# A top-4-of-32 expert stage in plain fp32: weights multiplied without halves, from six buffers of two megabytes

## The chip, the cores and the metric

One NeuronCore of one Trainium2 chip runs the whole program; the seven others idle. The metric is the device time of one execution in microseconds (us). Engines are named as in the profile: PE is TensorE (PEld its weight loads), DVE is VectorE, ACT is ScalarE, POOL is GpSimd, SP is SyncE, which here only issues transfers.

## The reference

A decoder block with one layer, 512 tokens, 1024 channels, all in float32. The first sublayer mixes tokens (a state space branch and a sparse attention branch); the change doesn't touch it. The second sublayer is this one, for each token over its 4 best of 32 experts:

```python
def expert_block(args):
    e, toks, g = args
    xb = jnp.take(xt, toks, axis=0, mode='clip')
    hdn = xb @ w_up[e] + b_up[e]                 # 1024 -> 2048
    h_gate, h_lin = jnp.split(hdn, 2, axis=-1)
    h_gate = jnp.minimum(h_gate, SWIGLU_LIMIT)
    h_lin = jnp.clip(h_lin, -SWIGLU_LIMIT, SWIGLU_LIMIT)
    act = (h_lin + 1.0) * (h_gate * jax.nn.sigmoid(SWIGLU_ALPHA * h_gate))
    y = act @ w_down[e] + b_down[e]              # 1024 -> 1024
    return y * g[:, None].astype(y.dtype)
```

The outputs are added up by token, and a layer norm of 2^0.25 h plus that sum ends the program. Each expert has 8 MB of w_up and 4 MB of w_down; all 32 are used.

## The kernel before, in words

The program has a front (layer norm, the combined projection, both mixers, the output projection, the router) and then the **expert stage**, which is most of the time. Each engine has a program of its own, in an order written out by hand, and they meet in semaphores; no scheduler moves anything.

**Blocks and turns.** Tokens are worked on in blocks of 96 rows (`BLK`), each with one expert. With these inputs there are 32 blocks, one for each expert. A *turn* of the loop (`blk(i)` on PE, ACT, DVE and POOL, and the loop on SP) does the up products of block i+1 and then the down products of block i. A turn -1 ahead of the loop does the ups of block 0, and the downs of block 31 follow it. `final` is the number of turns in the loop, 31.

**Parts.** Weights come in 12 parts a turn (`PARTS`), 8 for up and 4 for down, of 128 partitions x 2048 numbers (1 MB), into six buffers `raw`. Up part p is rows 128p to 128p+127 of w_up, a row in each partition; down part p is 256 rows of w_down, two neighbouring rows in each partition. SP issues them (`up`, `down`, lines 446 and 451). It refills a buffer when DVE has split what was in it (`s_lo`).

**Halves.** A product of full precision is put together from three reduced ones (fp32r). For each part ACT copies the weights to fp32r (`hi`, line 838, the upper half) and DVE subtracts that from the weights (`lo`, line 1205, the lower half); there are four pairs of buffers for halves, `w_hi` and `w_lo`, freed by PE (`s_cu`). The token block and the activations are split in the same way after their transposes: `T_hi` on ACT (line 896) and `T_lo` on DVE (line 1316). `product` on PE then does upper x upper, lower x upper and upper x lower (lines 1778, 1779, 1780), each 128 x 96 stationary (tokens) and 128 x 512 moving (weights). A turn has 32 such triples for up (8 parts x 4 banks of PSUM) and 16 for down (4 parts x 2 rows of a partition x 2 banks).

**What else PE does in a turn.** Four bias products in bf16 open it (line 1786, `up_part` with p == 0). `T4` (line 1764) does four transposes at a time: the activations of block i after up parts 0 and 1, the gathered tokens of block i+2 after up parts 6 and 7. Ahead of the loop are `gated_biases` (line 1757, plain fp32), which begin the sums with the down biases, and `first_rows` (line 1727, plain fp32), which gather block 0 by products with marks.

**The others.** ACT does the sigmoids (`sigm`, line 914) and the scaled copy of the output (`y_back`, line 945), DVE the clipping and gating (`swiglu`, lines 1323, 1327, 1332) and the token and row numbers, POOL the indirect transfers: tokens in (line 597), gates in (605), outputs added to `sum_rows` in HBM (613). After the last block PE adds its output to the sums (lines 1856 and 1861) and the last layer norm follows.

The front uses plain fp32 products too, for example line 1571, gate tiles of 8 products 128 x 512, 16 tiles.

Of the kernel before, what the change touches and what calls it, by code (L numbers as in the profile page):

```python
# [25 lines left out]
P = 128  # L26
# [17 lines left out]
PARTS = 12  # L44
PART = 2048
NRAW, NSPLIT = 6, 4
AHEAD = 8
# [38 lines left out]
def build(nc, a, out):  # L86
# [14 lines left out]
    with ExitStack() as ctx:  # L101
# [134 lines left out]

        split_at = [(at_ring, 4 * PART * (NRAW + 2 * r)) for r in range(NSPLIT - 1)] + [(at_scr, 0)]
        w_hi = [over(f"w_hi{r}", [P, PART], F32R, *where) for r, where in enumerate(split_at)]
        w_lo = [over(f"w_lo{r}", [P, PART], F32R, where[0], where[1] + 4 * PART) for r, where in enumerate(split_at)]
        x_hi, x_lo = (over(f"x_{q}", [P, KD, BLK], F32R, at_u, 4096 * r) for r, q in enumerate(("hi", "lo")))  # L240
        a_hi, a_lo = (over(f"a_{q}", [P, KD, BLK], F32R, at_v, 4096 * r) for r, q in enumerate(("hi", "lo")))
# [57 lines left out]
        s_tr, s_thi, s_tlo = sem("moe_transposed"), sem("transposed_upper"), sem("transposed_lower")  # L299
        s_raw = [sem(f"part_loaded{i}") for i in range(NRAW)]  # L300
        s_hi, s_lo = sem("upper_parts_ready"), sem("part_split")
# [78 lines left out]
        def hi_of(c):  # L380

            return w_hi[(AHEAD + c) % NSPLIT]

        def lo_of(c):

            return w_lo[(AHEAD + c) % NSPLIT]

# [5 lines left out]
        def _(sp):  # L393
# [49 lines left out]
            def up(t, c, e, p):  # L443

                src = a["w_up"][0, bass.ds(e, 1), P * p:P * p + P, :].rearrange("o p n -> p (o n)")
                sp.dma_start(raw_of(c), src).then_inc(s_raw[(AHEAD + c) % NRAW], 16)

            def down(t, c, e, p):

                src = a["w_down"][0, bass.ds(e, 1), 2 * P * p:2 * P * p + 2 * P, :].rearrange("o (p k) n -> p (o k n)", k=2)  # L450
                sp.dma_start(raw_of(c), src).then_inc(s_raw[(AHEAD + c) % NRAW], 16)
# [3 lines left out]
            for p in range(8):  # L455
                if p >= NRAW:
                    sp.wait_ge(s_lo, p - NRAW + 1)
                up(-1, p + 4, 0, p)

            sp.wait_ge(s_scat, 16 * TT * TOPK)  # L460
            sp.dma_start(slots[:, 0:NE], first_list.rearrange("(p b) o -> p (b o)", p=BLK)).then_inc(s_slots, 16)
            sp.wait_ge(s_tab, 1)
            final = sp.value_load(etab_i[0:1, NB:NB + 1], min_val=NE - 1, max_val=NB - 2)

            sp.wait_ge(s_tr, 2)

            with sp.Fori(0, final) as i:
                now = sp.value_load(etab_i[0:1, bass.ds(i, 1)], min_val=0, max_val=NE - 1)
                later = sp.value_load(etab_i[0:1, bass.ds(i + 1, 1)], min_val=0, max_val=NE - 1)
# [7 lines left out]
            for c in range(4):  # L477
                sp.wait_ge(s_lo, part_no(final, c) - NRAW + 1)
                down(final, c, now, c)
# [13 lines left out]
        def _(pool):  # L493
# [124 lines left out]
            for t in range(TT):  # L618
                write_first(t)
            pool.wait_ge(s_h1row, 16 * TT)  # L620
# [5 lines left out]
            final = pool.value_load(etab_i[0:1, NB:NB + 1], min_val=NE - 1, max_val=NB - 2)  # L626
# [31 lines left out]
        def _(act):  # L658
# [174 lines left out]
            def hi(t, c):  # L833

                act.wait_ge(s_raw[(AHEAD + c) % NRAW], (t * 2 + (AHEAD + c) // NRAW) * 16 + 16)
                if not (isinstance(t, int) and part_no(t, c) < NSPLIT):
                    act.wait_ge(s_cu, part_no(t, c) - NSPLIT + 1)
                s.activation(hi_of(c)[:, :], raw_of(c), ACT.Copy).then_inc(s_hi, 1)  # L838


# [48 lines left out]
            hi(-1, 4)  # L889
            gate_exps(3)  # L890
            hi(-1, 5)

            def T_hi(dst, half, job, bank):
# [3 lines left out]
                             ACT.Copy).then_inc(s_thi, 1)  # L897

            for half in range(2):
                T_hi(x_hi, half, half, 2 + half)  # L900
# [3 lines left out]
            hi(-1, 6)  # L904
# [11 lines left out]
            for c in range(7, 15):  # L916
                hi(-1, c)
            sigm(-1, 11)
            hi(-1, 15)
            for half in range(2):  # L920
                T_hi(x_hi, half, 2 + half, 6 + half)
# [28 lines left out]
            final = act.value_load(etab_i[0:1, NB:NB + 1], min_val=NE - 1, max_val=NB - 2)  # L950
            with act.Fori(0, final) as i:
                blk(i)
            for half in range(2):
                T_hi(a_hi, half, final * 4 + 4 + half, 6 + half)
            y_back(final, 3)
# [929 lines left out]
```

## Time and profile before

| | |
|---|---|
| Time of three runs | 1738.66, 1738.14, 1737.85 us; median 1738.14 |
| Span of the profiled execution | 1738.5 us; the record gives no other time for it |
| TensorE busy | 1668.7 us, 96% of the span |
| VectorE busy | 1502.9 us, 86% |
| ScalarE busy | 1062.2 us, 61% |
| GpSimd busy | 466.9 us, 27% |
| HBM read | 454.15 MB |
| Weight loads in the expert stage | 256 up and 128 down, 1024 KB each |

Busy times of different engines overlap. Matmuls are pipelined, and the time of one in the records (some 0.39 us in the expert stage) includes its way through the array; the distance from one start to the next says what it costs. A group that names a line gives the line of the kernel before.

### The profile page before, as it was taken

The page shows a single profiled execution, that of the slowest core. Times are in us where ns is not written, and L with a number is a line of the kernel's source. Part 1 is how long each engine was busy: PE and PEld are TensorE (multiplying, and loading weights), DVE is VectorE, ACT ScalarE, POOL GpSimd, SP SyncE. Part 2 cuts the span into 40 slices and gives each one's busy share as a digit, 9 for nine tenths or more (in the row PEclk, how much of TensorE's full clock was granted, in tenths as well). Part 3 has the DMA queues.
Part 4 walks back from the last instruction along what each step waited for, and adds up shares of the span by engine and source line. Part 5 has one row for each costly group of instructions (what it writes and reads, how often), then busy time and mean ns, then how long its engine had stood idle before and what let it go on. Part 6 is the DMA issues. An engine that isn't in the chain of part 4 may idle for free.

```text
span 1738.5 us, 22182 instructions
## 1 busy us (share of the span) xinstructions
PE 1668.7 (96%) x7129; PEld 1088.9 (63%) x7129; DVE 1502.9 (86%) x1689; ACT 1062.2 (61%) x1015; POOL 466.9 (27%) x298
## 2 busy tenths in 40 slices
PE   4999999999998999999999999999999999999996
PEld 2333344466576577777777777777777777777763
DVE  5999886656667899999999999999999999999995
ACT  4323212266444577777777777777777777777771
POOL 4864200074533021122222121212222121211210
PEclk9998999999998999999999999999999999999997
DMA  5111113110407999999999999999999999999973
GB/s 174 49 52 49 49 49 121 49 69 30 142 37 263 375 353 361 361 364 376 366 368 362 372 377 355 370 357 376 368 363 360 373 376 365 365 361 377 378 277 106
DMA packets 91902, 464.76 MB, mean 267 GB/s; under 512 B 21290, under 2 KB 21406, under 8 KB 42617
## 3 DMA queue, kind: packets, MB, share of 16 engines
q1 hardware_dynamic: 80240, 441.67, 66.7%
q0 software_dynamic: 9776, 18.41, 4.3%
q10 hardware_dynamic: 1848, 4.24, 0.7%
q8 instruction: 17, 0.28, 0.1%
q14 instruction: 21, 0.16, 0.0%
HBM read 454.15 MB, written 18.53 MB: 272 GB/s over the span
## 4 chain that ended last, share of the span: by engine, by line
PE 83%; DVE 12%; issue 2%; ACT 1%; DMA 1%; POOL 1%; ACTq 0%; DVEq 0%; POOLq 0%
PE ps L1778 19%; PE ps L1780 19%; PE ps L1779 19%; PE ps L1571 6%; PE ps L1764 3%; DVE w_lo L1205 2%; PE ps L1498 2%; PE ps L1479 2%; PE ps L1493 2%; PE ps L1786 2%; PE ps L1487 1%; PE ps L1680 1%; PE ps L1681 1%; PE ps L1682 1%; DVE scr L1065 1%
## 5 line engine op out<-in xcount | busy, mean ns | idle before, releaser
L1205 DVE TENSOR_TENSOR w_lo<-raw,w_hi 128x2048 fp32r<-128x2048 f32 x384 | 873.7, 2288 | 73.1 <-ACT w_hi L838 71.9
L838 ACT ACTIVATE w_hi<-raw 128x2048 fp32r<-128x2048 f32 x384 | 737.0, 1919 | 239.1 <-PE ps L1780 237.8
L1778 PE MATMUL ps<-w_hi,x_hi 128*96 128x512 f32 x1024 | 414.1, 404 | 0.0
L1780 PE MATMUL ps<-w_lo,x_hi 128*96 128x512 f32 x1024 | 403.0, 394 | 0.0
L1779 PE MATMUL ps<-w_hi,x_lo 128*96 128x512 f32 x1024 | 402.2, 393 | 0.0
L1778 PEld LDWEIGHTS ps<-w_hi,x_hi 128*96 128x96 f32 x1024 | 168.2, 164 | 67.0 <-issue 2.0
L1778 PE MATMUL ps<-w_hi,a_hi 128*96 128x512 f32 x512 | 204.7, 400 | 5.7 <-DVE a_lo L1316 5.7
L1780 PEld LDWEIGHTS ps<-w_lo,x_hi 128*96 128x96 f32 x1024 | 165.3, 161 | 70.8
L1779 PEld LDWEIGHTS ps<-w_hi,x_lo 128*96 128x96 f32 x1024 | 165.9, 162 | 63.9
L605 POOL DMA_INDIRECT gate_now<-gate_rows,row_now x32 | 79.8, 2495 | 455.0 <-DVE tok_out L1346 439.9
L1779 PE MATMUL ps<-w_hi,a_lo 128*96 128x512 f32 x512 | 201.9, 394 | 0.0
L1780 PE MATMUL ps<-w_lo,a_hi 128*96 128x512 f32 x512 | 201.8, 394 | 0.0
L613 POOL DMA_INDIRECT sum_rows<-far,tok_out x31 | 77.1, 2488 | 335.8 <-ACT far L945 335.8
L1498 PE MATMUL ps<-ring 128*128 128x512 f32 x256 | 118.6, 622 | 2.9 <-ACT ring L687 2.0
L1571 PE MATMUL ps<-ring 128*128 128x512 f32 x256 | 111.5, 595 | 0.0
L1778 PEld LDWEIGHTS ps<-w_hi,a_hi 128*96 128x96 f32 x512 | 83.1, 162 | 39.4 <-issue 5.8
L1780 PEld LDWEIGHTS ps<-w_lo,a_hi 128*96 128x96 f32 x512 | 83.1, 162 | 36.5
L1779 PEld LDWEIGHTS ps<-w_hi,a_lo 128*96 128x96 f32 x512 | 83.3, 163 | 33.6
L1498 PEld LDWEIGHTS ps<-ring 128*128 128x128 f32 x256 | 50.2, 200 | 71.3 <-issue 69.0
L597 POOL DMA_INDIRECT scr<-h_rows,tok_now x32 | 70.0, 2189 | 83.6 <-DVE tok_now L1340 74.0
L1571 PEld LDWEIGHTS ps<-ring 128*128 128x128 f32 x256 | 48.1, 190 | 61.6 <-issue 61.3
L945 ACT ACTIVATE far<-ps,gate_now 96x512 f32<-96x512 f32 x64 | 40.3, 678 | 43.5 <-PE ps L1780 43.5
(325 smaller groups left out, 2002.5 us busy)
## 6 DMA issues: line engine op xcount, KB each, us to landing
raw<-in_w_up SPq DMA_DIRECT2D x256, 1024.0 KB, 8.2
raw<-in_w_down SPq DMA_DIRECT2D x128, 1024.0 KB, 10.6
ring<-in_w_in SPq DMA_DIRECT2D x9, 2048.0 KB, 7.8
ring<-in_w_glu SPq DMA_DIRECT2D x4, 1024.0 KB, 6.2
ring<-in_w_o SPq DMA_DIRECT2D x2, 2048.0 KB, 11.7
h<-in_x SPq DMA_DIRECT2D x4, 512.0 KB, 5.6
ring<-in_w_attn_proj SPq DMA_DIRECT2D x1, 2048.0 KB, 8.1
h_rows<-h ACTq DMA_DIRECT2D x4, 512.0 KB
```

The costliest lines, as they stand in the source:

```text
L597: g.indirect_dma_start(xg[:, :], None, h1_rows, bass.IndirectOffsetOnAxis(ap=tok_now[:, 0:1], axis=0), bounds_check=last_tok, oob_is_err=F ...
L605: g.indirect_dma_start(gate_now[:, :], None, gate_rows, bass.IndirectOffsetOnAxis(ap=row_now[:, 0:1], axis=0), bounds_check=last_row, oob_ ...
L613: g.indirect_dma_start(sum_rows, bass.IndirectOffsetOnAxis(ap=tok_out[:, 0:1], axis=0), ysb.rearrange("p a b -> p (a b)"), None, bounds_ch ...
L838: s.activation(hi_of(c)[:, :], raw_of(c), ACT.Copy).then_inc(s_hi, 1)
L945: s.activation(ysb[:, r, :], ps[4 + r][0:BLK, :], ACT.Copy, scale=gate_now[:, 0:1]).then_inc(s_ysb, 1)
L1205: d.tensor_tensor(lo_of(c)[:, :], raw_of(c), hi_of(c)[:, :], ALU.subtract).then_inc(s_lo, 1)
L1498: ins = mm(o[:, :], w[:, k, c:c + P], hT[:, k, :], start=k == 0, stop=k == KD - 1)
L1571: ins = mm(ps[n % 2][:, :], gate_weights(g)[:, k, :], hT[:, k, :], start=k == 0, stop=k == KD - 1)
L1764: ins = tr(ps[bank][:, BLK * k:BLK * k + BLK], cols(k), ident[0:BLK, 0:BLK])
L1778: mm(o, xh, hi_of(c)[:, col], start=start, stop=False)
L1779: mm(o, xl, hi_of(c)[:, col], start=False, stop=False)
L1780: return mm(o, xh, lo_of(c)[:, col], start=False, stop=stop)
```

## The change

The halves are gone. PE multiplies the fp32 weights as they were loaded with fp32 tokens (`xT`, `aT`), one product where there were three. Nothing is split, so `hi`, `lo`, `T_hi` and `T_lo` go; a copy on ACT, `keep_T`, stays for the transposes. The six buffers have 4096 numbers in each partition (2 MB), and a turn has 6 parts, 4 up and 2 down. An up part is 256 rows, two neighbouring rows in each partition, a down part 512 rows, four in each: 16 KB in one run. So that channels meet their weights, the transposes take every second column of the tokens and every fourth of the activations (`every`). PE waits for the load itself (`part_in`), and SP refills a buffer when PE has done with the part (`s_cu`). SP issues the loads of turn 0 before it reads the table of blocks; the list of tokens is read by POOL instead of SP; the table holds the number of further blocks, to which each engine adds 31.

```diff
-PARTS = 12
-PART = 2048
-NRAW, NSPLIT = 6, 4
-AHEAD = 8
+PARTS, UPS = 6, 4
+PART = 4096
+NRAW = 6
+AHEAD = 4
...
-        x_hi, x_lo = (over(f"x_{q}", [P, KD, BLK], F32R, at_u, 4096 * r) for r, q in enumerate(("hi", "lo")))
-        a_hi, a_lo = (over(f"a_{q}", [P, KD, BLK], F32R, at_v, 4096 * r) for r, q in enumerate(("hi", "lo")))
+        xT, aT = over("x_T", [P, KD, BLK], F32, at_u), over("a_T", [P, KD, BLK], F32, at_v)
...
             def up(t, c, e, p):
 
-                src = a["w_up"][0, bass.ds(e, 1), P * p:P * p + P, :].rearrange("o p n -> p (o n)")
+                src = a["w_up"][0, bass.ds(e, 1), 2 * P * p:2 * P * p + 2 * P, :].rearrange("o (p k) n -> p (o k n)", k=2)
...
                 for c in range(PARTS):
-                    sp.wait_ge(s_lo, part_no(i, c) - NRAW + 1)
-                    if c < 8:
-                        up(i, c, later, c)
+                    sp.wait_ge(s_cu, i * PARTS + (part_no(1, c) - NRAW + 1))
+                    if c < UPS:
+                        up(i + 1, c, later, c)
                     else:
-                        down(i, c, now, c - 8)
+                        down(i + 1, c, now, c - UPS)
...
             def blk(i):
 
-                hi(i, 4)
-                T_hi(a_hi, 0, i * 4 + 4, 6)
-                hi(i, 5)
-                T_hi(a_hi, 1, i * 4 + 5, 7)
-                for c in range(6, 11):
-                    hi(i, c)
-                sigm(i, 7)
-                hi(i, 11)
                 for half in range(2):
-                    T_hi(x_hi, half, i * 4 + 6 + half, 6 + half)
-                for c in range(12, 15):
-                    hi(i, c)
-                y_back(i, 11)
-                hi(i, 15)
+                    keep_T(aT, half, i * 4 + 4 + half, 6 + half)
+                sigm(i, UPS - 1)
+                for half in range(2):
+                    keep_T(xT, half, i * 4 + 6 + half, 6 + half)
+                y_back(i, PARTS - 1)
...
             def blk(i):
 
                 next_token(i + 2)
-                lo(i, 4)
...
                 next_row(i)
-                lo(i, 10)
-                swiglu(i, 7)
...
+                swiglu(i, UPS - 1)
                 pick_expert(i + 2)
...
             def a_cols(half):
 
-                return lambda k: act_s[:, half, 2 * P * (k // 2) + k % 2:2 * P * (k // 2) + 2 * P:2]
-
-            def product(o, xh, xl, c, w, stop, start=False):
-
-                col = slice(w, w + 512)
-                mm(o, xh, hi_of(c)[:, col], start=start, stop=False)
-                mm(o, xl, hi_of(c)[:, col], start=False, stop=False)
-                return mm(o, xh, lo_of(c)[:, col], start=False, stop=stop)
+                return lambda k: act_s[:, half, every(4, 512 * half, 4 * half + k)]
+
+            def part_in(t, c):
+
+                pe.wait_ge(s_raw[(AHEAD + c) % NRAW], (t + (AHEAD + c) // NRAW) * 16 + 16)
...
-                pe.wait_ge(s_lo, part_no(t, c) + 1)
-                for n in range(4):
-                    ins = product(ps[n][0:BLK, :], x_hi[:, p, :], x_lo[:, p, :], c, 512 * n, p == KD - 1)
+                part_in(t, c)
+                for kk in (2 * p, 2 * p + 1):
+                    for n in range(4):
+                        w = 2 * DFF * (kk % 2) + 512 * n
+                        ins = mm(ps[n][0:BLK, :], xT[:, kk, :], raw_of(c)[:, w:w + 512], start=False, stop=kk == KD - 1)
                 ins.then_inc(s_cu, 1)
```

The order of instructions on PE, in the loop, from the bias products that open a turn: w_hi, w_lo are the halves of the weights, x_hi and x_lo those of the tokens, ident is the identity of the transposes, far holds the activations. Before:

```order
L1786 MATMUL ps<-bias,pick 96x512 [waits pick_ready]
L1786 MATMUL ps<-bias,pick 96x512 x3
...
L1778 MATMUL ps<-w_hi_60,x_hi 96x512 [waits part_split]
L1779 MATMUL ps<-w_hi_60,x_lo 96x512
L1780 MATMUL ps<-w_lo_64,x_hi 96x512
...
L1764 MATMUL ps<-ident,far 128x96 [waits transposed_lower]
L1764 MATMUL ps<-ident,far 128x96 x3
```

The changed kernel at the same place (its line 1716 is the bias product, 1721 the up product, 1697 the transpose):

```order
L1716 MATMUL ps<-bias,pick 96x512 [waits pick_ready]
L1716 MATMUL ps<-bias,pick 96x512 x3
...
L1721 MATMUL ps<-raw,x_T 96x512 [waits part_loaded4]
L1721 MATMUL ps<-raw,x_T 96x512 x7
...
L1697 MATMUL ps<-ident,far 128x96 [waits transposed_kept]
L1697 MATMUL ps<-ident,far 128x96 x3
...
L1721 MATMUL ps<-raw,x_T 96x512 [waits part_loaded5]
L1721 MATMUL ps<-raw,x_T 96x512 x7
```

Where a part had four triples behind a wait for DVE's split there are now eight plain products behind a wait for the load; the first transposes stand behind 8 products instead of 12 matmuls. In a turn 48 triples become 48 products.

The last instructions of the expert stage on PE, after the loop: y_ready is given by ACT's scaled copy. Before, and then changed:

```order
L1778 MATMUL ps<-w_hi_63,a_hi 96x512
L1779 MATMUL ps<-w_hi_63,a_lo 96x512
L1780 MATMUL ps<-w_lo_67,a_hi 96x512
L1856 MATMUL ps<-h,ident 128x512 [waits y_loaded0]
```

```order
L1733 MATMUL ps<-raw,a_T 96x512 [waits part_loaded4]
L1733 MATMUL ps<-raw,a_T 96x512 x7
L1733 MATMUL ps<-raw,a_T 96x512 [waits part_loaded5]
L1733 MATMUL ps<-raw,a_T 96x512 x7
L1788 MATMUL ps<-h,ident 128x512 [waits y_loaded0]
```

The 16 down products of the last block stay 16, as two parts of eight; what follows them is the same.

## Rows read from the trace of the kernel before

**Rows 1.** The page, part 4: the chain that ended last, by engine.
```profile
PE 83%; DVE 12%; issue 2%; ACT 1%; DMA 1%; POOL 1%; ACTq 0%; DVEq 0%; POOLq 0%
```

**Rows 2.** Windows: stretch, its length, busy us by engine, granted clock, DMA share, GB/s.
```profile
560.00:577.00 17.00, 17.00 (x72) 11.06 (x72) 16.97 (x15) 9.97 (x6) 2.74 (x4) 1.00 0.93 356
580.00:584.00 4.00, 0.00 (x0) 0.00 (x0) 4.00 (x9) 1.55 (x3) 0.00 (x0) 0.58 1.02 432
800.00:1000.00 200.00, 200.00 (x922) 141.99 (x921) 184.77 (x148) 148.06 (x112) 46.03 (x22) 1.00 0.99 368
```

**Rows 3.** Timeline of PE: start, us until the last ends, instruction, idle time before it.
```profile
546.65 1.94 PE L1786 MATMUL ps<-bias,pick 96*96 96x512 bf16 x4 [0.60 <-DVE x_lo L1316]
584.17 1.94 PE L1786 MATMUL ps<-bias,pick 96*96 96x512 bf16 x4 [4.24 <-DVE x_lo L1316]
621.45 1.03 PE L1786 MATMUL ps<-bias,pick 96*96 96x512 bf16 x4
...
1656.09 1.03 PE L1786 MATMUL ps<-bias,pick 96*96 96x512 bf16 x4
1691.75 1.08 PE L1764 MATMUL ps<-ident,far 96*128 96x96 f32 x8
1698.49 0.74 PE L1778 MATMUL ps<-w_hi,a_hi 128*96 128x512 f32 x1 [5.66 <-DVE a_lo L1316]
...
1711.99 1.88 PE L1856 MATMUL ps<-h,ident 128*128 128x512 f32 x4
```

**Rows 4.** Timeline of PE: 46 starts of split down products apart.
```profile
1003.46 0.39 PE L1779 MATMUL ps<-w_hi,a_lo 128*96 128x512 f32 x1
...
1014.10 0.39 PE L1780 MATMUL ps<-w_lo,a_hi 128*96 128x512 f32 x1
```

**Rows 5.** The page, part 5: busy us, mean ns of one, idle before.
```profile
L1205 DVE TENSOR_TENSOR w_lo<-raw,w_hi 128x2048 fp32r<-128x2048 f32 x384 | 873.7, 2288 | 73.1 <-ACT w_hi L838 71.9
```

**Rows 6.** Line 1571: its group, and two of its weight loads, 18 steps apart.
```profile
L1571 PE MATMUL ps<-ring 128*128 128x512 f32 x256 | 111.5, 595 | 0.0
...
304.25 0.19 PEld L1571 LDWEIGHTS ps<-ring 128*128 128x128 f32 x1 [0.24 <-issue]
...
311.97 0.19 PEld L1571 LDWEIGHTS ps<-ring 128*128 128x128 f32 x1 [0.24 <-issue]
```

**Rows 7.** Timeline of PEld: two weight loads of the gated biases.
```profile
567.42 0.18 PEld L1757 LDWEIGHTS ps<-scr 32*128 32x128 f32 x1 [0.24 <-issue]
567.85 0.18 PEld L1757 LDWEIGHTS ps<-scr 32*128 32x128 f32 x1 [0.24 <-issue]
```

**Rows 8.** Timeline of PE around the gated biases of the third 128 tokens.
```profile
566.56 0.40 PE L1780 MATMUL ps<-w_lo,x_hi 128*96 128x512 f32 x1
566.89 1.98 PE L1757 MATMUL ps<-scr 32*128 32x512 f32 x4
568.80 0.48 PE L1778 MATMUL ps<-w_hi,x_hi 128*96 128x512 f32 x1
569.11 0.40 PE L1779 MATMUL ps<-w_hi,x_lo 128*96 128x512 f32 x1
```

**Rows 9.** Lines, shapes apart, PEld: transposes of activations and of tokens.
```profile
L1764 PEld LDWEIGHTS ps<-ident,far 96*128 96x128 f32 x256 | 40.3, 207 | 6.9
L1764 PEld LDWEIGHTS ps<-ident,scr 96*128 96x128 f32 x256 | 28.6, 140 | 11.1 <-issue 0.8
```

**Rows 10.** Timelines of DVE and ACT: end of the first SwiGLU; ahead of the last products.
```profile
581.81 1.28 DVE L1332 SCALAR_TENSOR_TENSOR far<-qiT 96x512 f32<-96x512 f32 x2
...
1691.95 1.26 ACT L945 ACTIVATE far<-ps,gate_now 96x512 f32<-96x512 f32 x2 [0.89 <-PE ps L1780]
...
1694.91 0.86 ACT L896 ACTIVATE a_hi<-ps 128x384 fp32r<-128x384 f32 x2
```

More of the change, by code:

```diff
@@ L465, in _ @@
[L465 to L469, printed above, removed]
+            for p in range(UPS):
+                up(-1, p + PARTS - UPS, 0, p)
+            for c in range(PARTS):
+                if part_no(0, c) >= NRAW:
+                    sp.wait_ge(s_cu, part_no(0, c) - NRAW + 1)
+                if c < UPS:
+                    up(0, c, 1, c)
+                else:
+                    down(0, c, 0, c - UPS)
@@ L470, in _ @@
+            sp.wait_ge(s_tab, 1)
+            final = sp.snap(sp.value_load(etab_i[0:1, NB:NB + 1], min_val=0, max_val=BTAIL - 1) + (NE - 1))
+            turns_left = sp.snap(final - 1)
+            with sp.Fori(0, turns_left) as i:
+                now = sp.value_load(etab_i[0:1, bass.ds(i + 1, 1)], min_val=0, max_val=NE - 1)
+                later = sp.value_load(etab_i[0:1, bass.ds(i + 2, 1)], min_val=0, max_val=NE - 1)
                 for c in range(PARTS):
-                    sp.wait_ge(s_lo, part_no(i, c) - NRAW + 1)
@@ L1311, in sums @@
                                            bank[:, :], ALU.mult, ALU.add).then_inc(s_gbf, 1)
-            def T_lo(dst, upper, half, job, bank):
-                dve.wait_ge(s_thi, job + 1)
-                four = lambda x: x[:, 4 * half:4 * half + 4, :].rearrange("p k t -> p (k t)")
-                d.tensor_tensor(four(dst), ps[bank][:, 0:4 * BLK], four(upper), ALU.subtract).then_inc(s_tlo, 1)
             def swiglu(t, c):
@@ L1410, in _ @@
                 assert step.n == PER
-            for half in range(2):
-                T_lo(a_lo, a_hi, half, final * 4 + 4 + half, 6 + half)
             next_row(final)
@@ L1720, in _, with every @@
                     route_lg(t - 1)
+            def every(step, rows, kk):
+                return slice(P * step * (kk // step) + kk % step - rows, P * step * (kk // step) + P * step - rows, step)
             def first_rows(t):
@@ L1725, in first_rows @@
                     for k in range(4):
[L1726 to L1727 removed]
+                        ins = mm(ps[2 + half][:, BLK * k:BLK * k + BLK], h[:, t, every(2, 0, 4 * half + k)], in_first[:, t, :],
                                  start=False,
@@ L1795, in down_part @@
                     pe.wait_ge(s_ysb, t * 2 + 1)
-                pe.wait_ge(s_lo, part_no(t, c) + 1)
-                for k in range(2):
+                part_in(t, c)
+                for k in range(4):
                     for r in range(2):
-                        kk = 2 * p + k
-                        ins = product(ps[4 + r][0:BLK, :], a_hi[:, kk, :], a_lo[:, kk, :], c, DFF * k + 512 * r,
-                                      kk == KD - 1, start=kk == 0)
+                        kk = 4 * p + k
+                        w = DFF * k + 512 * r
+                        ins = mm(ps[4 + r][0:BLK, :], aT[:, kk, :], raw_of(c)[:, w:w + 512], start=kk == 0,
+                                 stop=kk == KD - 1)
                 ins.then_inc(s_cu, 1)
@@ L1806, in blk @@
                 pe.wait_ge(s_act, i * 2 + 2)
-                pe.wait_ge(s_tlo, i * 4 + 4)
+                pe.wait_ge(s_tk, i * 4 + 4)
                 pe.wait_ge(s_b3, i + 2)
-                for c in range(8):
+                for c in range(UPS):
                     up_part(i, c, c)
@@ L1829, in _ @@
                     gated_biases(1)
-                if p == 4:
+                if p == 2:
                     pe.wait_ge(s_gbf, 2)
                     gated_biases(2)
-                if p == 6:
-                    pe.wait_ge(s_gbf, 4)
-                    pe.wait_ge(s_gat, 16)
-                if p >= 6:
-                    T4(x_cols(p - 6), p - 4, p)
+            pe.wait_ge(s_gbf, 4)
+            pe.wait_ge(s_gat, 16)
+            for half in range(2):
+                T4(x_cols(half), 2 + half, 6 + half)
             pe.wait_ge(s_gbf, 6)
@@ L1846, in _ @@
                 T4(a_cols(half), final * 4 + 4 + half, 6 + half)
-            pe.wait_ge(s_tlo, final * 4 + 6)
-            for c in range(4):
+            pe.wait_ge(s_tk, final * 4 + 6)
+            for c in range(PARTS - UPS):
                 down_part(final, c, c)
```

125 lines of the change are left out of this document (36 added, 89 removed).

## The prediction

> **What bounds the kernel now.** I read the chain of waits by engine first: TensorE holds 83% of it [rows 1]. The windows say where: in the middle of the expert stage TensorE is busy 200.00 of 200 us, at full granted clock, while the DMA engines are busy 0.99 of the time at 368 GB/s [rows 2]. So two resources are nearly full, and the question is which one sets the pace. The timeline of the bias products, which open each turn, decides it: turn 1 opens at 621.45, turn 30 at 1656.09, 29 turns of 35.68 us, and turn 30 is over at 1691.75, 35.66 us later [rows 3]. Inside a turn there is no gap: from the start at 1003.46 to that at 1014.10 there are 46 steps from one split matmul to the next, 0.2313 us each [rows 4]. A turn has 48 products (32 up, 16 down) of 3 matmuls, 144 x 0.2313 = 33.3 us; the other 2.4 us are 16 transposes in four groups, and four bias products. TensorE sets the pace, DMA stands just behind it. VectorE's 384 subtractions for the lower halves, 873.7 us in all [rows 5], and ScalarE's copies are hidden under TensorE, so that taking them away gives nothing by itself.
>
> **The price of a plain fp32 product.** The kernel already has such products in its front: line 1571 multiplies plain fp32 tiles, 128x512 moving. The table of lines counts 256 matmul records there, while the order of the program has 16 tiles of 8 matmuls, 128: two records for one product [rows 6]. Their weight loads start at 304.25 and 311.97, 18 steps apart: 0.4289 us a record [rows 6]. One product is therefore 0.858 us against 3 x 0.2313 = 0.694 us for the split one: **1.24 times as long, not shorter**. The line 1757 products, plain fp32 too, run among the weight loads (DMA busy 0.93 [rows 2]) and step from 567.42 to 567.85, 0.43 us [rows 7]: I add nothing for loads beside them. A record's pace follows the 512 moving columns, so I take it for 96 stationary columns as for the 128 of the rows.
>
> The Trainium skill (FP8 and Floating Point Precision, TensorE Precision Notes) says that true fp32 makes four passes, high and low half of either operand with each other. Two records of 0.4289 us agree with that, and the split code is the same product without low times low. Another page of the Trainium skill (Perfetto Trace Analysis, Engine Utilization) puts fp32 at half of the array's output rate; read as the whole price of a product, one record of 0.4289 us, it speaks for the first rival below.
>
> **A turn after the change.** Products: 48 x 2 x 0.4289 = 41.2 us. Transposes and bias products stay, 2.4 us. Two costs are new:
> - Leaving and entering plain fp32. At line 1757 four records, with a split matmul before and one after, take 2.55 us (566.56 to 569.11), against 4 x 0.429 + 2 x 0.231 = 2.18: 0.37 us for going in and out [rows 8]. Now each of the four transpose groups and the bias group stands between plain products: 5 a turn. Nothing is the lower bound, 0.37 us the upper; I take 0.30, since the return to products is partly in the 2.4 us: 1.5 us.
> - The 16 KB runs put two (up) or four (down) neighbouring rows in one partition, so the transposes read every second column of the tokens and every fourth of the activations. Reading every second (the operand far) makes the loads of a transpose 207 ns in the mean instead of 140 (scr) [rows 9]. For 16 transposes at that difference, 0.07 us, the upper bound is 1.1 us if nothing hides it; nothing is the lower bound; I take 0.3 us.
>
> Sum: 41.2 + 2.4 + 1.5 + 0.3 = **45.4 us**, 9.7 more than 35.7. Bounds: 43.6 with neither new cost, 46.2 with the switches at 0.37 and twice my stride term.
>
> **What hides the rest.** Weights: 12 MB (12.58 million bytes) a turn need 277 GB/s in 45.4 us, where 368 GB/s were moved. A buffer is refilled once TensorE is done with it and is wanted five parts of 7 us later, so the larger pieces wait on nobody. SP issues 6 instead of 12 loads a turn; its wait for a part's last product has only later weight loads behind it. In the loop VectorE keeps the SwiGLU and the token arithmetic, ScalarE the sigmoids, the transposes' copies and the output scaling, all started earlier than now and under 14 us of down products. What is late next is therefore nothing but TensorE.
>
> **Start and end.** Now the first bias starts at 546.65 and turn 0 at 584.17 [rows 3]. The x_lo subtractions ahead of it go (0.9 us less); the strided loads of the marked rows (line 1727, 48 records on the way there) may cost 1.5 us (nothing to 3): 547.3. Bias 1.4, 64 records 27.45, two moments at the lower of the two clock levels 0.7, 12 records of gated biases with their switches 5.75: the ups end at 582.5. SwiGLU cannot start earlier, but no longer stands behind subtractions; three pairs of 1.28 us, the last of which [rows 10] now starts at 581.81, give 3.8 us: turn 0 starts at 586.3. It took 37.28 us, 1.6 more than its successors, after an idle stretch with the granted clock at 0.58 [rows 2, 3]; I keep the 1.6.
> 31 turns: 31 x 45.4 = 1407.4, end at 1995.3. Then the last output scaling 1.26 and the copies 0.86 [rows 10] and 0.5 for the handovers: 2.6 us (now 6.7, 1691.75 to 1698.49, with two subtractions and an earlier weight half ahead). The last 16 products: 32 records, 13.7, plus 0.3 for the switch and 1.0 for clock (nothing to 2.4: now 48 matmuls take 13.5 us there instead of 11.1 [rows 3]): 2012.9. What follows line 1711.99, 26.5 us to the end of the span, does not change: 2039.4. The span I work from is 1738.5, the median 1738.14: **2039 us**, 17% slower.
>
> **Rivals.**
> 1. *Faster: a plain product is one record.* If two records for one product were a matter of counting, 48 x 0.4289 + 2.4 + 1.8 is under 25 us a turn, and the supply of weights becomes the bound: 12.58 MB at 368 GB/s is 34.2 us, 1.5 less than now, 31 x 1.5 = 46 us: about 1692 us. Below 0.63 us a product the supply sets the pace, below 0.66 the kernel is faster than now. For it: halves and their engines' work go, and a page of the skill can be read so. Against it: 256 records for 128 matmuls, each at its own 0.4289 us start. 5%.
> 2. *Switches and strides are free.* Pipelines cover both; 43.6 us a turn and 2039 - 56 = 1983 us. For it: split products next to transposes show no such loss. Against it: the 0.37 us of rows 8. 14%.
> 3. *Supply becomes the bound in spite of fewer bytes a second.* If 2 MB loads in 16 KB runs moved only 250 GB/s, a turn would be 50.3 us and the kernel 2039 + 31 x 4.9 = 2191 us. It decides below 277 GB/s. Against it: 368 GB/s with smaller runs. 3%.
>
> **How the numbers follow.** My forecast, TensorE bound at 44.9 to 46.2 us a turn, has 78%: 2024 to 2064 us with 31 turns of -0.5 to +0.8. The second rival is taken into the range, its low end 1983; the first and third stay out: 1983 to 2064. About 0.2% is what a measurement of this kernel can tell from no change; faster by more needs the first rival, 0.05; within it 0.01, slower 0.94.
>
> **What would show it.** In the profile of the changed kernel: 3072 matmul records on the raw weights (1536 products), stepping by 0.43 us; bias groups 45.4 us apart (43.6: second rival; 34: first); TensorE busy in all of the middle and DMA at about 0.75 at 280 GB/s; no idle of TensorE put down to a weight load (if there is, the third); VectorE busy under a third of the span. Two moments to look at are the steps around a transpose group, 0.3 us longer than records and transposes alone, and the loads of the activations' transposes, read at a stride of four. The prediction is wrong if products step by one record each, or if TensorE waits for weights.

## The result, and the profile after

| | before | after |
|---|---|---|
| median of 4 runs | 1738.4 us (1737.85 to 1739.93) | 1990.61 us (1987.59 to 1991.53) |
| profiled run: time, span | 1738.66 us, 1738.5 us | 1991.21 us, 1989.4 us |
| turn of the expert loop | 35.68 us | 43.85 us |
| VectorE busy in the loop, of 200 us | 184.77 us | 17.90 us |
| DMA share and rate in the loop | 0.99, 368 GB/s | 0.82, 298 GB/s |

The change makes the kernel slower: the ratio of the times is 1.1442, with a 95% interval of 1.1425 to 1.1459. I had forecast 2039 us and a range of 1983 to 2064. The sign is right, and so is what sets the pace. The forecast itself is 48 us too high: the time lies outside the 2024 to 2064 us that had 78%, and inside the range only because its low end was drawn down to the second rival's 1983.

The page of the changed kernel: busy time by engine, the chain by engine [rows 1 before], and the two groups that hold the products.

```profile
PE 1929.7 (97%) x5593; PEld 854.5 (43%) x5593; DVE 582.6 (29%) x1175; ACT 343.4 (17%) x631; POOL 343.6 (17%) x299
...
PE 90%; DVE 7%; ACT 1%; issue 1%; DMA 0%; ACTq 0%; another core or an unknown queue 0%; POOL 0%; DVEq 0%; POOLq 0%
...
L1721 PE MATMUL ps<-raw,x_T 128*96 128x512 f32 x2048 | 905.1, 595 | 0.0
...
L1733 PEld LDWEIGHTS ps<-raw,a_T 128*96 128x96 f32 x1024 | 165.5, 164 | 257.0 <-issue 257.0
```

2048 + 1024 records for 1536 products: two each, as at line 1571 before [rows 6]. None of the idle time ahead of them is put down to a DMA, so TensorE never waits for weights. The 873.7 us of subtractions [rows 5] are gone, and nothing came of it: TensorE's share of the chain only rose.

Windows of the changed kernel, columns as in [rows 2]; the first two lie at the start of turn 0, the third is the stretch shown before:

```profile
583.00:587.00 4.00, 2.87 (x7) 1.41 (x7) 2.58 (x8) 0.00 (x0) 0.53 (x1) 0.59 0.96 393
587.00:591.00 4.00, 4.00 (x6) 1.34 (x6) 0.00 (x0) 0.00 (x0) 0.00 (x0) 0.56 0.44 143
800.00:1000.00 200.00, 200.00 (x530) 82.27 (x529) 17.90 (x46) 18.53 (x36) 22.38 (x20) 1.00 0.82 298
```

TensorE is busy 200.00 of 200 us at full granted clock, as before, while the DMA engines went from 0.99 to 0.82: the one resource that was nearly as full as TensorE has room now, and only TensorE has more to do.

Timeline of TensorE in the changed kernel, the entries that answer to [rows 3]:

```profile
542.47 1.66 PE L1716 MATMUL ps<-bias,pick 96*96 96x512 bf16 x4 [2.81 <-ACT x_T L877]
...
584.20 1.94 PE L1716 MATMUL ps<-bias,pick 96*96 96x512 bf16 x4 [1.13 <-DVE far L1290]
...
631.19 1.03 PE L1716 MATMUL ps<-bias,pick 96*96 96x512 bf16 x4
...
981.96 1.03 PE L1716 MATMUL ps<-bias,pick 96*96 96x512 bf16 x4
...
1025.81 1.03 PE L1716 MATMUL ps<-bias,pick 96*96 96x512 bf16 x4
1026.67 2.74 PE L1721 MATMUL ps<-raw,x_T 128*96 128x512 f32 x6
...
1902.74 1.03 PE L1716 MATMUL ps<-bias,pick 96*96 96x512 bf16 x4
...
1946.59 1.10 PE L1697 MATMUL ps<-ident,far 96*128 96x96 f32 x8
1949.02 13.97 PE L1733 MATMUL ps<-raw,a_T 128*96 128x512 f32 x32 [1.34 <-ACT a_T L877]
1962.83 1.88 PE L1788 MATMUL ps<-h,ident 128*128 128x512 f32 x4
```

One turn, 981.96 to 1025.81, is 43.85 us; 631.19 to 1902.74 is 29 turns of 43.85. What a turn is made of shows inside one. Weight loads (PEld) ahead of and in a group of transposes, and the same group on PE:

```profile
987.98 0.16 PEld L1721 LDWEIGHTS ps<-raw,x_T 128*96 128x96 f32 x1 [0.27 <-issue]
988.41 0.16 PEld L1721 LDWEIGHTS ps<-raw,x_T 128*96 128x96 f32 x1 [0.27 <-issue]
...
989.27 0.20 PEld L1697 LDWEIGHTS ps<-ident,far 96*128 96x128 f32 x1 [0.27 <-issue]
989.70 0.44 PEld L1697 LDWEIGHTS ps<-ident,far 96*128 96x128 f32 x3 [0.23 <-issue]
```

```profile
989.69 0.61 PE L1697 MATMUL ps<-ident,far 96*128 96x96 f32 x4
990.14 0.59 PE L1721 MATMUL ps<-raw,x_T 128*96 128x512 f32 x1
```

Records step by 0.43 us, the group of four transposes takes 0.45 (989.69 to 990.14), and the bias group 0.87 (1025.81 to 1026.67). 96 x 0.4289 + 4 x 0.45 + 0.87 = 43.84 us: the whole turn, with nothing over for going in and out of plain fp32.

The turn is 8.17 us longer than before. 48 products that each cost 0.858 us instead of 0.694 make 7.9 of it, and the transposes most of the rest; 31 such turns make 253 us, and the two kernels are 252 us apart.

### The profile page after: what moved, and what is told of

Same layout as the page of the kernel before. It is cut to its first block, busy times and chain, and to the rows that moved or that the text cites. A ratio compares the mean times of both kernels' runs of the same rounds, so it can differ in the third digit from the quotient of the medians.

```text
span 1989.4 us, 16295 instructions
## 1 busy us (share of the span) xinstructions
PE 1929.7 (97%) x5593; PEld 854.5 (43%) x5593; DVE 582.6 (29%) x1175; ACT 343.4 (17%) x631; POOL 343.6 (17%) x299
## 4 chain that ended last, share of the span: by engine, by line
PE 90%; DVE 7%; ACT 1%; issue 1%; DMA 0%; ACTq 0%; another core or an unknown queue 0%; POOL 0%; DVEq 0%; POOLq 0%
PE ps L1721 44%; PE ps L1733 22%; PE ps L1501 6%; PE ps L1697 3%; PE ps L1428 2%; PE ps L1716 1%; PE ps L1409 1%; PE ps L1423 1%; PE ps L1417 1%; DVE scr L1034 1%; PE ps L1419 1%; PE ps L1418 1%; DVE scr L1033 1%; PE ps L1660 1%; PE ps L1610 1%
## 5 line engine op out<-in xcount | busy, mean ns | idle before, releaser
L1721 PE MATMUL ps<-raw,x_T 128*96 128x512 f32 x2048 | 905.1, 595 | 0.0
L1721 PEld LDWEIGHTS ps<-raw,x_T 128*96 128x96 f32 x2048 | 331.7, 166 | 487.9 <-issue 483.2
L1733 PE MATMUL ps<-raw,a_T 128*96 128x512 f32 x1024 | 444.8, 592 | 1.3 <-ACT a_T L877 1.3
L1733 PEld LDWEIGHTS ps<-raw,a_T 128*96 128x96 f32 x1024 | 165.5, 164 | 257.0 <-issue 257.0
L602 POOL DMA_INDIRECT sum_rows<-far,tok_out x31 | 45.4, 1465 | 1041.3 <-ACT far L914 973.8
L1281 DVE TENSOR_SCALAR qiT<-ps 96x512 f32<-96x512 f32 x64 | 41.1, 682 | 625.9 <-PE ps L1721 625.9
L594 POOL DMA_INDIRECT gate_now<-gate_rows,row_now x32 | 31.3, 978 | 185.4 <-DVE tok_out L1304 185.1
L1697 PEld LDWEIGHTS ps<-ident,far 96*128 96x128 f32 x256 | 40.7, 210 | 31.4 <-issue 31.4
L1697 PEld LDWEIGHTS ps<-ident,scr 96*128 96x128 f32 x256 | 40.2, 207 | 31.5 <-issue 31.5
L1290 DVE SCALAR_TENSOR_TENSOR far<-qiT 96x512 f32<-96x512 f32 x64 | 41.1, 681 | 0.0
L1285 DVE SCALAR_TENSOR_TENSOR qiT<-qiT,ps 96x512 f32<-96x512 f32 x64 | 40.7, 675 | 0.0
```

Source lines behind the costliest of these rows:

```text
L602: g.indirect_dma_start(sum_rows, bass.IndirectOffsetOnAxis(ap=tok_out[:, 0:1], axis=0), ysb.rearrange("p a b -> p (a b)"), None, bounds_ch ...
L1281: d.tensor_scalar(swl[half], ps[2 + half][0:BLK, :], LIMIT + 1.0, 1.0 - LIMIT, ALU.min, ALU.max)\
L1285: d.scalar_tensor_tensor(sig[half], sig[half], SIG_LIMIT, ps[half][0:BLK, :], ALU.min, ALU.mult)\
L1290: d.scalar_tensor_tensor(act_s[:, half, :], sig[half], LIMIT * SIG_LIMIT, swl[half], ALU.min, ALU.mult).then_inc(s_act, 1)
L1697: ins = tr(ps[bank][:, BLK * k:BLK * k + BLK], cols(k), ident[0:BLK, 0:BLK])
L1721: ins = mm(ps[n][0:BLK, :], xT[:, kk, :], raw_of(c)[:, w:w + 512], start=False, stop=kk == KD - 1)
```

## The experiments

The two theories from which I began:

- **A.** TensorE alone sets the pace, with two records to a product. A turn is the sum of its records; the 0.37 us of [rows 8] came from the 32-row tiles of the gated biases and has no counterpart in the loop. The layout of the loads is indifferent.
- **B.** A switch to or from plain fp32 has a price, and what seems free here is hidden in the steps. Beside it stand the rivals on the DMA side, that the 16 KB runs or the 2 MB buffers cost or bring something of their own.

### Half of the products left out

```diff
-                for kk in (2 * p, 2 * p + 1):
+                for kk in (2 * p + 1,):
...
-                for k in range(4):
+                for k in (1, 3):
...
```

> Half of the expert products are left out (every second contraction step), loads as in the changed kernel, so the output lacks half of each sum. TensorE theory (a plain product is two records of 0.4289 us, and TensorE alone sets the turn): 24 products x 0.858 + 2.7 = 23.3 us of TensorE work a turn, less than the loads can keep up with, so the turn becomes the time of 12.58 MB: 34.2 us at the 368 GB/s seen before, possibly 30 at 420; whole kernel about 1690 us, 1560 at the fast end. Rival (the loads in 16 KB runs already set the 43.85 us turn): the turn stays at 43.8 us and the kernel at 1990.

Measured: 1647.39 us in one run (1739.79 for the kernel before beside it). Window of the loop, and the timeline of TensorE (four turns apart):

```profile
800.00:1000.00 200.00, 157.11 (x420) 66.89 (x419) 27.10 (x68) 25.14 (x50) 26.84 (x24) 0.86 1.00 395
```

```profile
907.62 1.03 PE L1716 MATMUL ps<-bias,pick 96*96 96x512 bf16 x4
...
927.07 0.91 PE L1697 MATMUL ps<-ident,scr 96*128 96x96 f32 x4 [7.22 <-DMA scr<-h_rows,tok_now]
...
1040.25 1.03 PE L1716 MATMUL ps<-bias,pick 96*96 96x512 bf16 x4
```

132.63 / 4 = 33.16 us a turn. TensorE's work is halved, and the kernel comes against the supply of weights: DMA share 1.00 at 395 GB/s, and TensorE idle a fifth of the time. The profile puts all of that idle time down to the gather of the tokens, 42.9 us in six waits, 7.22 of them in the one shown; the gather runs among the weight loads. The turn is 1.0 us under the 34.2 that I expected, and the time 43 us under my 1690: the rate was 395 GB/s, where I had taken 368. So the supply is a floor at 33.2 us a turn, 10.7 us below the changed kernel and only 2.5 below the kernel before. It also says what the first rival (a product in one record) would have been: not 1692 us but, by this kernel, which has as many records in a turn, about 1650.

### The same with runs of 8 KB

```diff
+                for r in range(2):
+                    sp.dma_start(raw_of(c)[:, 2048 * r:2048 * r + 2048], src[:, 2048 * r:2048 * r + 2048])\
+                        .then_inc(s_raw[(AHEAD + c) % NRAW], 16)
...
```

> As half_left_out, but every 2 MB load is issued as two loads of 1 MB with 8 KB runs in a partition, as before the change. If the length of the runs matters to the supply, this turn is longer than that of half_left_out by several per cent; if the run length is indifferent, both turns agree within 1%. My guess: within 2%.

Measured: 1647.58 us in one run, and in the window:

```profile
800.00:1000.00 200.00, 158.37 (x408) 65.33 (x408) 26.39 (x66) 24.19 (x49) 26.91 (x24) 0.92 1.00 395
```

The same rate with the length of the run halved, in a kernel that the supply bounds (a turn takes 33.1 and 33.2 us in the mean). The 16 KB runs bring nothing here, even where they could count.

### The changed kernel with runs of 8 KB

The edit of the loads above, on the changed kernel as it is.

> The changed kernel with each 2 MB load issued as two of 1 MB in 8 KB runs; all products there. TensorE theory: turn stays 43.85 us, time 1990 us within 0.2%, TensorE never waits for a load. Rival (larger runs bought some of the turn or cost some): the turn moves by 0.3 us or more, 10 us in all.

Measured: 1992.26 us (1988.04 to 1996.48 in 2 runs), 1.1459 times the kernel before, interval 1.1386 to 1.1532, which holds the changed kernel's 1.1442. Two runs 8 us apart tell little; the turn tells more: it is 43.85 us in the mean here too. The window of the loop shows TensorE at 200.00 of 200 us, DMA at 0.83 and 302 GB/s. The length of the runs neither costs nor brings anything as long as TensorE sets the pace.

### A quarter of the up products left out

```diff
-                    for n in range(4):
+                    for n in range(0, 4, 2) if kk % 2 == 0 else range(4):
```

> 8 of the 32 up products of each turn are left out (two of four banks at every second contraction step), all else as in the changed kernel. TensorE theory: turn 43.85 - 8 x 0.858 = 36.99 us, and 32 x 6.86 = 219.6 us less in all: 1771 us, if the loads keep up at 340 GB/s plus the gathers. Rival (a product costs one record of time, the rest of the turn is something else): turn 40.4 us, 1881 us.

Measured: 1773.4 us in one run. Timeline of TensorE:

```profile
911.50 1.03 PE L1716 MATMUL ps<-bias,pick 96*96 96x512 bf16 x4
...
948.48 1.03 PE L1716 MATMUL ps<-bias,pick 96*96 96x512 bf16 x4
...
985.46 1.03 PE L1716 MATMUL ps<-bias,pick 96*96 96x512 bf16 x4
```

A turn is 36.98 us: 43.85 less 16 x 0.4289 is 36.99. The price of a product is linear down to here, with DMA at 0.93 and 352 GB/s and still no wait for weights. A few turns of the run are longer (up to 39.05 us), with three short waits for the gather, 2.7 us in all.

### Every transpose by itself between products

Theory B's strongest case: the four transposes of a group are placed singly, each between two products, so that there are 16 changes a turn in place of 4, and the bias group.

```diff
+            between = []
...
+                        if n % 2 and between:
+                            between.pop(0)()
...
-                        T4(a_cols(c), i * 4 + 4 + c, 6 + c)
+                        later_T4(a_cols(c), i * 4 + 4 + c, 6 + c)
...
-                        T4(x_cols(c - 2), i * 4 + 4 + c, 4 + c)
+                        later_T4(x_cols(c - 2), i * 4 + 4 + c, 4 + c)
```

> The changed kernel, with the four transposes of a group in the loop put one by one between products of the next part (16 places a turn instead of 4), same work. What I now read from the changed kernel's trace (going between plain products of 128 rows and transposes costs nothing beyond the transposes' own 0.45 us for four): turn 43.85 us plus or minus 0.3, time 1990. The term of my prediction (0.30 us for each place): 12 more places, turn 47.4 us, time about 2100 us.

Measured: 1979.55 us in one run, where I expected 1990: faster and not slower. Timeline of TensorE:

```profile
944.22 1.88 PE L1735 MATMUL ps<-raw,x_T 128*96 128x512 f32 x4
945.93 0.25 PE L1707 MATMUL ps<-ident,far 96*128 96x96 f32 x1
946.02 1.88 PE L1735 MATMUL ps<-raw,x_T 128*96 128x512 f32 x4
947.74 0.25 PE L1707 MATMUL ps<-ident,far 96*128 96x96 f32 x1
```

A transpose takes 0.09 us between products, and four records before it 1.71, so 0.4289 each. A turn is 43.45 us (935.54 to 978.99), 0.4 less, a little more than the 0.3 that I had allowed. Between products and transposes no price of a change is left, and theory B falls there. The only change of data type in these turns is that to the bf16 bias group and back; its 0.87 us are four bf16 steps of 0.216 (measured in the last experiment), so it has no room for a price either. What is gained is about 16 x (0.45/4 - 0.09) = 0.36 us. The weight loads say where: a single transpose's load lies under the long product before it, as does the first of a group (989.27 in the fence above), but the other three of a group fill the 0.44 us from 989.70 on, which is all the time that the group takes.

### Gated biases over 128 rows

The 32-row tiles of line 1690 are read as 128-row tiles with 96 rows of zeros; the sum is the same.

```diff
-                    mm(bank[:, :], gdT[:, P * t:P * t + P], b_dn[:, 512 * r:512 * r + 512], start=True,
+                    mm(bank[:, :], E[:, 7 * DFF + P * t:7 * DFF + P * t + P], E[:, 5 * DFF + 512 * r:5 * DFF + 512 * r + 512], start=True,
...
```

> The changed kernel, with the gated biases contracted over 128 rows, 96 of them zeros, instead of 32. Theory A (the 0.37 us around line 1757 come from a tile of 32 rows beside tiles of 128): the third group's four records, from the last up record before it to the second after, take 4 x 0.429 + 2 x 0.429 us with nothing extra, where the changed kernel shows 0.2 to 0.4 us extra; whole time unchanged within 2 us. Theory B (they come from entering and leaving plain fp32 or from the wait for the sums ahead of the group): the extra stays in this kernel as in the changed one.

Measured: 1991.43 us in one run. Timelines of TensorE, first the changed kernel, then this one:

```profile
571.23 1.98 PE L1690 MATMUL ps<-scr 32*128 32x512 f32 x4
573.13 1.96 PE L1721 MATMUL ps<-raw,x_T 128*96 128x512 f32 x4
```

```profile
546.82 1.06 PE L1722 MATMUL ps<-bias,pick 96*96 96x512 bf16 x2 [4.28 <-issue]
...
574.86 1.88 PE L1696 MATMUL ps<-scr 128*128 128x512 f32 x4
576.58 1.88 PE L1727 MATMUL ps<-raw,x_T 128*96 128x512 f32 x4
```

Weight loads seven steps apart around the same group, in the changed kernel and then in this one:

```profile
570.27 0.16 PEld L1721 LDWEIGHTS ps<-raw,x_T 128*96 128x96 f32 x1 [0.27 <-issue]
...
573.64 0.16 PEld L1721 LDWEIGHTS ps<-raw,x_T 128*96 128x96 f32 x1 [0.27 <-issue]
```

```profile
574.01 0.16 PEld L1727 LDWEIGHTS ps<-raw,x_T 128*96 128x96 f32 x1 [0.27 <-issue]
...
577.01 0.16 PEld L1727 LDWEIGHTS ps<-raw,x_T 128*96 128x96 f32 x1 [0.27 <-issue]
```

In the changed kernel the group of four took 1.90 us, although all its neighbours are plain fp32 now; with 128 rows it takes 1.72, which is 4 x 0.43. With the steps on either side of the group the surplus is 3.37 - 7 x 0.4289 = 0.37 us in the changed kernel, as much as in [rows 8] between split products, and nothing here (3.00). So the surplus that I had read in [rows 8] as leaving and entering plain fp32 belongs to the change between tiles of 32 and of 128 rows. The time as a whole is no test of this. It came out as expected by luck: the first bias of this kernel started at 546.82 instead of 542.47, for a reason that the trace doesn't name, and turn 0 took 43.87 us instead of 46.99.

### The split kernel with 2 MB loads

The other half of the change alone: halves and their engines' work as before, but the loads of 2 MB in 16 KB runs, and with them the strided transposes. The buffers are then three pairs.

```diff
-                sp.dma_start(raw_of(c), src).then_inc(s_raw[(AHEAD + c) % NRAW], 16)
+                sp.dma_start(pair_of(c), src).then_inc(s_raw[(AHEAD + c) % NRAW], 16)
...
-                for c in range(PARTS):
-                    sp.wait_ge(s_lo, part_no(i, c) - NRAW + 1)
+                for c in range(0, PARTS, 2):
+                    sp.wait_ge(s_lo, part_no(i, c) - NRAW + 2)
```

> The kernel before with all its halves, but the loads of the changed one: 2 MB in 16 KB runs, three pairs of its buffers, tokens read at every second and activations at every fourth column. TensorE theory (the layout and the larger loads do nothing to a turn but the strided transposes, 2 x 0.1 us): turn 35.85 us, time 1738 + 6 = 1744 us. Rival (larger loads speed up a kernel whose DMA stands at 0.98): faster than 1738 by 10 us or more. Second rival (three buffers of 2 MB are too few beside a DMA share of 0.98): TensorE waits for splits behind loads, turn 36.5 us or more, 1765 us.

Measured: 1817.75 us (1814.04 to 1821.47 in 2 runs), 1.0449 times the kernel before, interval 1.0402 to 1.0497. The window of the loop, and the waits from 800 to 1200 us (total us, times, longest):

```profile
800.00:1000.00 200.00, 193.85 (x872) 137.14 (x871) 174.44 (x146) 140.33 (x108) 44.31 (x20) 0.99 0.90 340
```

```profile
ACT w_hi L843 <- DMA raw<-in_w_down: 46.6, 20, 4.1
...
ACT w_hi L843 <- DMA raw<-in_w_up: 15.1, 11, 2.0
```

A loss of 78 us, the way of the second rival in the expectation and three times its size. The bias groups show how it comes:

```profile
813.28 1.03 PE L1794 MATMUL ps<-bias,pick 96*96 96x512 bf16 x4
849.15 1.03 PE L1794 MATMUL ps<-bias,pick 96*96 96x512 bf16 x4
885.45 1.06 PE L1794 MATMUL ps<-bias,pick 96*96 96x512 bf16 x4 [0.20 <-DVE pick L1308]
926.12 1.03 PE L1794 MATMUL ps<-bias,pick 96*96 96x512 bf16 x4
```

Some turns take 35.87 us, what the strides explain (the next kernel has the same), others up to 42.6; the mean is 38.24, 2.56 more than before and 79 us in 31 turns. A pair comes free only when the second of its halves is done, and 2 MB must land whole before its first part is read; with three pairs the supply stops and starts (0.90 at 340 GB/s instead of 0.99 at 368), and ScalarE, the first reader, waits for it. The rows show these waits; that it is the size of the buffers and not the layout is what the next kernel tells.

### The split kernel with the new layout in 1 MB loads

The lines with a minus are those of the kernel just shown; `down` is changed in the same way.

```diff
-                src = a["w_up"][0, bass.ds(e, 1), P * p:P * p + 2 * P, :].rearrange("o (p k) n -> p (o k n)", k=2)
-                sp.dma_start(pair_of(c), src).then_inc(s_raw[(AHEAD + c) % NRAW], 16)
+                src = a["w_up"][0, bass.ds(e, 1), P * (p - p % 2):P * (p - p % 2) + 2 * P, :].rearrange("o (p k) n -> p (o k n)", k=2)
+                sp.dma_start(raw_of(c), src[:, PART * (p % 2):PART * (p % 2) + PART]).then_inc(s_raw[(AHEAD + c) % NRAW], 16)
```

> As split_2mb_loads (the kernel before with halves, neighbouring rows in a partition, strided transposes), but every part is again a load of its own of 1 MB in 8 KB runs, with six buffers that are refilled one by one. If the 78 us of split_2mb_loads come from the coarse buffers (three pairs, a pair refilled only when both its parts are split), they go: turn 35.65 + 2 x 0.1 = 35.85 us, time 1745 us (1740 to 1750). If they come from the layout in memory or the strided reads, they stay: about 1815 us.

Measured: 1745.17 us (1741.71 to 1746.22 in 6 runs), 1.0032 times the kernel before, interval 1.0014 to 1.0051.

```profile
800.00:1000.00 200.00, 200.00 (x916) 142.97 (x915) 184.06 (x149) 147.54 (x112) 44.93 (x22) 1.00 0.98 365
```

Six buffers refilled one by one bring some 70 of the 78 us back (each against the kernel before run beside it), with the rows in the new order and the transposes strided. The runs are shorter again too, but their length was indifferent at a DMA share of 1.00. So the coarse buffers cost the split kernel 4%, and the strides 0.2 us a turn (35.87 us in nearly every turn, against 35.65). In the changed kernel the 2 MB buffers are harmless: there are six of them, and with half of the products left out six such buffers carried 395 GB/s. TensorE also asks for less a second there; whether three buffers would do then was not run.

### The split kernel with bf16 halves

The way on that the runs point to: a plain product costs 0.858 us, the split one 0.694, and TensorE sets the pace, so a shorter step of the split product is what pays.

```diff
-        w_hi = [over(f"w_hi{r}", [P, PART], F32R, *where) for r, where in enumerate(split_at)]
+        w_hi = [over(f"w_hi{r}", [P, PART], BF16, *where) for r, where in enumerate(split_at)]
```

(`w_lo`, `x_hi`, `x_lo`, `a_hi` and `a_lo` in the same way.)

> The kernel before with upper and lower halves kept in bf16 instead of fp32r (16 instead of some 22 significant bits of each factor are kept); same order, same three matmuls. The bf16 bias products step by 0.2165 us against 0.2313 of the fp32r ones; if bf16 products with 96 columns keep that pace, TensorE needs 144 x 0.2165 + 2.4 = 33.6 us a turn, just above the 33.2 us that the loads alone took in half_left_out, so the turn is 33.6 to 34.5 us and the time 1738 - 31 x 1.6 = about 1690 us (1675 to 1705). Rival (pace set by something else, such as the reads of the weights beside DMA, DVE and ACT): turn stays 35.6 us, 1738.

Measured: 1686.08 us (1683.26 to 1688.61 in 4 runs), 0.9687 times the kernel before, interval 0.9658 to 0.9716. Timeline of TensorE and window:

```profile
905.04 0.38 PE L1778 MATMUL ps<-w_hi,x_hi 128*96 128x512 bf16 x1
...
906.12 0.38 PE L1780 MATMUL ps<-w_lo,x_hi 128*96 128x512 bf16 x1
```

```profile
800.00:1000.00 200.00, 200.00 (x981) 118.78 (x980) 195.31 (x161) 158.19 (x120) 64.16 (x24) 1.00 1.01 390
```

Five steps in 1.08 us are 0.216 each, where the fp32r halves step by 0.2313 [rows 4]; an undisturbed turn is 33.50 us (899.85 to 933.35). The mean is 33.89, for the turns up to about 800 us take up to 36.7. This beats both kernels, at the price of accuracy: two bf16 halves keep some 16 bits of each factor, and what that does to the error was not measured. It is also near the end of this road: TensorE's 33.50 us, the supply's 33.2 and VectorE's 195.31 of 200 us are nearly level.

## Why the prediction was right, and where it was off

**What bounds the kernel** held. TensorE, not the supply and not VectorE, set the pace before, and taking 873.7 us of subtractions off VectorE gave nothing by itself. The half left out and the quarter left out bracket it: the supply's floor is 33.2 us a turn, and from 36.98 us up the turn follows TensorE's records one by one.

**The price of a product** held to the last digit: 2 x 0.4289 us, taken from two weight loads 18 steps apart in another stage of the kernel before [rows 6], and the same for 96 stationary columns as for 128. A bf16 product of the same size steps by 0.216 us (the last experiment), a quarter of that. With this the traces agree with what the Trainium skill says in FP8 and Floating Point Precision (TensorE Precision Notes), four passes for true fp32. In Perfetto Trace Analysis (Engine Utilization) the Trainium skill halves the array's output rate for what it calls FP32_LOW_HIGH; read as the whole price of a product, one record of 0.4289 us, that does not hold here, where every product has two.

**The step that failed** is "Leaving and entering plain fp32", put at 0.30 x 5 = 1.5 us a turn. It is nothing that these traces can tell. The term was read from one place, where two things change at once at the edges of the group: the kind of the product (split to plain) and the height of the tile (128 rows to 32). With the kind the same on both sides the surplus was still there (0.37 us); with the height the same it was gone. The upper bound of 0.37 was right as a bound, and a value near it was a choice without ground: the nearer rows were the transposes, plain fp32 matmuls between split products of 128 rows, which my second rival named and which I gave 14%.

**The stride term** was 0.3 us and came out at about 0.2. Before, the two groups of plain-stride transposes took 0.35 us and the two at a stride of two 0.45; now all four take 0.45, so 2 x 0.10. The lines for it, from the kernel before; the first group ends with the step to 1003.46 in [rows 4]:

```profile
1002.65 0.40 PE L1780 MATMUL ps<-w_lo,x_hi 128*96 128x512 f32 x1
```

```profile
624.85 0.40 PE L1780 MATMUL ps<-w_lo,x_hi 128*96 128x512 f32 x1
...
625.76 0.39 PE L1779 MATMUL ps<-w_hi,x_lo 128*96 128x512 f32 x1
```

In each stretch two split matmuls stand beside the four transposes: 0.81 - 2 x 0.2313 = 0.35 and 0.91 - 2 x 0.2313 = 0.45. The split kernel in the new layout shows the same 0.2. A stride of four costs no more than one of two; weight loads of the transposes in the changed kernel, shapes apart:

```profile
L1697 PEld LDWEIGHTS ps<-ident,far 96*128 96x128 f32 x256 | 40.7, 210 | 31.4 <-issue 31.4
L1697 PEld LDWEIGHTS ps<-ident,scr 96*128 96x128 f32 x256 | 40.2, 207 | 31.5 <-issue 31.5
```

Before, far took 207 ns and scr 140 [rows 9].

**Turn.** 45.4 forecast, 43.85 measured, against a likeliest range of 44.9 to 46.2 and 43.6 for the second rival. The time came out next to that rival's: its switches are free, its strides nearly. That the range holds the time is thus the work of a rival at 14%, and by under 8 us, not of the forecast. The upper bound was also added up wrongly: with the switches at 0.37 and twice the stride term it is 46.05, not 46.2.

**Start.** The first bias was to start at 547.3 and started at 542.47; from there to turn 0, 39.0 us were forecast and 41.73 measured. Turn 0 thus started 2.1 us early (584.20 for 586.3): two larger errors nearly cancel, which is luck. The second is the clock: the first 48 records of products took 23.68 us (543.93 to 552.00 and 555.62 to 571.23) and not 20.59, with the granted clock at 0.50 and at 0.66 in parts of them, where I had put 0.7 us. The first can't be put down to the change: with nearly the same code ahead of it, the first bias starts at 543.06 with the transposes spread, at 539.76 with 8 KB runs and at 546.82 with 128-row biases. In these executions the clock is low at different moments of that stretch (from 530 to 534 us it is 0.50 in the changed kernel, 1.00 with 8 KB runs). TensorE's idle time of 2.81 us before the bias, 4.28 in the kernel with 128-row biases, isn't explained.

**Turn 0** took 46.99 us (584.20 to 631.19), 3.15 more than the others, where I kept the 1.6 of before. The granted clock was 0.59 and 0.56 in the two windows above, the lower of the two levels for most of 583 to 591, after TensorE had waited 1.13 us for the first SwiGLU; before, the window of the idle stretch was at 0.58 too [rows 2]. The 16 records from 585.93 to 595.08 took 9.15 us instead of 6.86, and the bias group 1.73 instead of 0.87: together the 3.15. In the kernel with 128-row biases the clock was 1.00 from 583 to 595 and turn 0 took 43.87 us, after a wait of 1.30 for the same SwiGLU. So the 3.15 is the clock, and the wait by itself doesn't bring it down; what does, no run here shows.

**End.** From 1946.59 to 1962.83 are 16.24 us, for 17.6: the handovers took 2.43 as forecast (2.6), but the last 32 records ran at full clock, 13.81 us instead of 15.0. The tail after it is 26.6 us for 26.5.

Sum: 2039.4 - 31 x 1.55 (turn) - 2.1 (start) + 1.5 (turn 0) - 1.4 (end) + 0.1 (tail) = 1989.5, and the span is 1989.4. 48 of the 50 us are the turn, and 1.5 of its 1.55 us the one term.

**The supply** was forecast at a share of 0.75 and 280 GB/s and was 0.82 and 298: 12.58 MB in the shorter turn are 287 GB/s, the rest are gathers and results. VectorE under a third of the span (29%), TensorE without a wait for weights and 3072 records all came as said. Rival 1 fell with the two records, rival 3 with the rate.

## What to carry to other kernels

Price a change of data type by the records that the profiler counts for one product and the step between their starts, taken from any stage of the same kernel that uses the type; here that gave the new product to the last digit. Work that is taken off an engine which doesn't set the pace gives nothing, and what takes its place on the one that does is paid in full. A surplus that is read at one place should be carried over only if its place differs from the new one in nothing else: look at the shape of the tiles first, and where a nearer row shows nothing, put the value there and the surplus at the end of the range.

## What the runs showed of the hardware that was not expected

- Four 32-row fp32 matmuls between 128-row products took 1.90 us instead of 1.72, and 0.37 us more with the steps next to them; with 128 rows, 96 of them zeros, nothing more.
- A 128x512 matmul with 96 stationary columns stepped by 0.216 us with bf16 operands, by 0.2313 with fp32r, and by 2 x 0.4289 with plain fp32.
- Over 200 us of a loop that the supply bounds the DMA engines moved 395 GB/s, with runs of 8 KB and of 16 KB alike (432 GB/s for some 4 us in [rows 2]). What cost rate was a small number of large buffers (340 GB/s with three of 2 MB).
- A strided weight load (0.21 us) was hidden behind a 0.43 us matmul, but not within a group of four transposes: 0.09 us for a transpose alone, 0.45 for four.
- TensorE's 2.8 to 4.3 us of idle time before the first bias, in kernels whose code differs little there, stayed open; no run was made for it, nor for what brings the granted clock down there.
